# The first modulation rows of a two-block transformer kernel: sixteen and ten places for weight pieces, four PSUM banks, and the context's rows ahead of the latent's

**Profile.** The page is one execution under the profiler, slowest core; times in us unless marked ns, Lnnn a source line. Parts: engine busy times, 40 slices in busy tenths (PEclk is TensorE's granted clock), DMA queues, the critical chain, the costliest instruction groups (busy, mean ns, idle before and its releaser), DMA issues. The chain is left out here.

```text
span 3713.3 us, 28692 instructions
## 1 busy us (share of the span) xinstructions
PE 3000.1 (81%) x8793; PEld 1565.7 (42%) x8793; DVE 2459.4 (66%) x5372; ACT 783.1 (21%) x1881; POOL 943.4 (25%) x842
## 2 busy tenths in 40 slices
PE   6898978599989779978778777877799787778776
PEld 1344447367533447735446222322244462223222
DVE  2345638699767758855756999666603459997665
ACT  1112122323222343312632111000112211110000
POOL 0000000222222123323321444433200014344332
PEclk8899978799999789999889999999999899999999
DMA  6666822699989569988766999999821169999998
GB/s 228 219 229 208 278 85 89 221 393 351 351 311 383 192 225 369 416 327 316 284 220 228 388 388 386 416 422 421 346 80 51 63 225 389 391 384 415 421 422 344
DMA packets 212970, 1102.21 MB, mean 297 GB/s; under 512 B 25076, under 2 KB 25408, under 8 KB 114512
## 3 DMA queue, kind: packets, MB, share of 16 engines
q0 software_dynamic: 114512, 818.87, 55.6%
q1 hardware_dynamic: 97168, 280.91, 21.1%
q10 hardware_dynamic: 1136, 0.61, 0.1%
HBM read 1099.18 MB, written 1.05 MB: 296 GB/s over the span
## 5 line engine op out<-in xcount | busy, mean ns | idle before, releaser
L2133 PE MATMUL PS<-AR 128*128 128x512 f32 x2456 | 1207.3, 637 | 403.5 <-DVE AR L2175 336.2
L2232 POOL DMA_INDIRECT AR<-in_uv,AR x768 | 868.1, 1130 | 1669.8 <-PE PS L2133 1088.1
L2180 DVE CUSTOM_DVE_ANT_0 AR<-AR 128x1024 f32<-128x1024 f32 x768 | 935.6, 1220 | 324.8 <-DMA AR<-in_uv,AR 323.9
L2133 PEld LDWEIGHTS PS<-AR 128*128 128x128 f32 x2456 | 471.5, 201 | 1091.5 <-DVE AR L2175 527.2
L776 PE MATMUL PS<-AR 128*128 128x512 f32 (+4 forms) x1176 | 504.4, 581 | 30.0 <-DMA AR<-in_w_in 15.8
L2145 ACT ACTIVATE AR<-AR 128x2 f32<-128x2 f32 x384 | 78.1, 203 | 1531.3 <-DVE AR L2180 1525.6
L776 PEld LDWEIGHTS PS<-AR 128*128 128x128 f32 x1176 | 221.2, 201 | 291.3 <-issue 248.7
L1077 PE MATMUL PS<-AR 128*128 128x256 f32 x1408 | 313.8, 381 | 3.0 <-DMA AR<-in_w_up_act 2.2
L1077 PEld LDWEIGHTS PS<-AR 128*128 128x128 f32 x1408 | 266.2, 191 | 62.1 <-issue 19.1
L349 DVE SCALAR_TENSOR_TENSOR AR<-AR,CC 128x512 f32<-128x512 f32 x280 | 212.8, 760 | 69.8 <-DMA AR<-in_w_mod 38.0
L2175 DVE TENSOR_SCALAR AR<-C,AR 128x128 f32<-128x128 f32 x512 | 156.6, 379 | 73.8 <-DVE AR L2180 57.6
(11 more groups left out here) (226 smaller groups left out, 2556.4 us busy)
## 6 DMA issues: line engine op xcount, KB each, us to landing
AR<-in_w_ada SPq DMA_DIRECT2D x160, 256.0 KB, 6.3
AR<-in_w_in SPq DMA_DIRECT2D x56, 512.0 KB, 5.5
AR<-in_w_mod SPq DMA_DIRECT2D x48, 512.0 KB, 5.1
AR<-in_w_mod SPq DMA_DIRECT2D x96, 256.0 KB, 4.5
AR<-in_peer_w_q SPq DMA_DIRECT2D x48, 512.0 KB, 3.3
AR<-in_w_up_act SPq DMA_DIRECT2D x44, 512.0 KB, 9.3
AR<-in_w_up_lin SPq DMA_DIRECT2D x44, 512.0 KB, 9.2
AR<-in_w_down SPq DMA_DIRECT2D x44, 512.0 KB, 9.7
```

What stands on the lines that cost most here:

```text
L2133: ins = pe.eng.matmul(acc[i][hh], e.dg(x), e.buf(x)[:, 1024 + 512 * hh:1536 + 512 * hh], start=(x == e.on[False][i][0]), stop=(x == e.on[F ...
L2180: v.eng.tensor_tensor_reduce(e.buf(x)[:, 0:1024], e.buf(x)[:, 0:1024], norm2(e).H[e.tiles[x // 128]], 1.0, 0.0, ALU.mult, ALU.add, DT[x // ...
L2232: g.eng.indirect_dma_start(e.buf(x), None, D["uv"][e.l], bass.IndirectOffsetOnAxis(ap=idx_at(x // 16, x % 16, 1), axis=0)).then_inc(*land. ...
```

**Timings so far.**

| what | us |
| --- | --- |
| median of 3 runs (lowest, highest) | 3715.44 (3713.74, 3718.95) |
| profiled execution, span | 3713.3 |
| PE busy | 3000.1 (81%) |
| DVE busy | 2459.4 (66%) |
| ACT busy | 783.1 (21%) |
| POOL busy | 943.4 (25%) |
| in the first 10 us of the span: PE busy | 0.00 |
| in 20 to 30 us: PE busy, DVE busy, ACT busy | 0.53, 3.91, 2.00 |
| in 50 to 60 us: PE busy, DVE busy, ACT busy | 6.95, 0.95, 0.00 |
| in 90 to 100 us: PE busy, DVE busy, ACT busy | 3.78, 5.17, 3.78 |

**Computes.**

```python
def first_block(x, c, ...):
    for l in range(2):
        mod = c_act @ w_ada[l] + b_ada[l]          # c_act = silu(c), 1024 -> 6 * 1024
        sh_m, sc_m, gt_m, sh_f, sc_f, gt_f = jnp.split(mod[:, None, :], N_MOD, axis=-1)
        h = rms_norm(x, g_pre_mix[l]) * (1.0 + sc_m) + sh_m
        y = token_mixer(h, w_in[l], ...)
        ...

def second_block(x, c, ctx, c_ctx, ...):
    for i in range(DEPTH):
        mod_l = [m[:, None, :] for m in jnp.split(jax.nn.silu(c) @ w_mod[i] + b_mod[i], 6, axis=-1)]
        mod_c = jnp.split(jax.nn.silu(c_ctx) @ w_mod[i] + b_mod[i], 6, axis=-1)
        nl = modulate(rmsnorm(hl, norm1_g[i]), mod_l[0], mod_l[1])
        nc = modulate(rmsnorm(hc, norm1_g[i]), mod_c[0], mod_c[1])
        ...
```

**Patch.** The context's 16 pieces each get a place of their own (`WIDE_C`: twelve in the area `sl`, four in the shared `raw` places), and the first block's 16 go round ten places (`WIDE_L`, in the areas `big` and `ht`). The matmuls of the stage go round four PSUM banks (`EARLY`) instead of one. Every engine does all of the context's half rows first and then all of the first block's. The order of the loads on SyncE is: the context's first four pieces, `ctx`, the other twelve, eight of the first block's, `x`, the other eight. `keep1`, which uses a place in `sl` later, now waits for the context's rows to be finished.

```diff
@@ -180,6 +180,8 @@
         ACS = [BIG[:, 512 * i:512 * i + 512] for i in range(2)]
         ACM = [area("acc")[:, 512 * i:512 * i + 512] for i in range(2)]
         FOUR = [0, 1, 2, 3]
+        WIDE_C = [SL[:, 1024 * i:1024 * i + 1024] for i in range(12)] + [RAW[:, 1024 * i:1024 * i + 1024] for i in range(4)]
+        WIDE_L = [BIG[:, 1024 * i:1024 * i + 1024] for i in range(1, 7)] + [HTt[:, 1024 * i:1024 * i + 1024] for i in range(4)]
 
         class Turned:
 
@@ -214,6 +216,7 @@
         turns = {}
         MAIN, SIDE, LINES, TURNS = (0, 1, 2, 3, 4, 5, 6), (7,), (0, 1, 2, 3), (4, 5, 6)
         FIRST, SIX, PAIR = {0: (0, 1, 2, 3), 1: (0, 1, 2, 3, 4)}, (0, 1, 2, 3, 4, 5), (6, 7)
+        EARLY = (4, 5, 6, 7)
         BESIDE, SUMS = (4, 5, 6), (5, 6)
         chunks = []
         raw_at = {}
@@ -265,8 +268,9 @@
         class Mods:
 
 
-            def __init__(self, key, w, row0, jobs, accs, frees, guard=(), every=1, own=()):
-                self.own, self.named = own, "own"
+            def __init__(self, key, w, row0, jobs, accs, frees, guard=(), every=1, own=(), wide=()):
+                self.own, self.named, self.wide = own, "own", wide
+                self.ring = EARLY if wide else SIDE
                 self.key, self.row0, self.jobs, self.accs = key, row0, jobs, accs
                 self.w = w
                 self.frees, self.guard, self.every = frees, list(guard), every
@@ -293,6 +297,8 @@
                                 sp.eng.dma_start(self.own[i], self.w[r, kh, :, 512 * c:512 * c + 512]).then_inc(
                                     *land.landed(f"{self.named}{i}", "raw", self.key, j, hh, kh, c))
                                 place[i] = ("piece", self.key, j, hh, kh, c)
+                        elif self.wide:
+                            self.fetch_wide(sp, j, hh, kh)
                         else:
                             load(sp, ("raw", self.key, j, hh, kh), self.w[r, kh].rearrange("p (c n) -> p c n", c=2),
                                  2, 512, [("piece", self.key, j, hh, kh)])
@@ -302,10 +308,22 @@
             def nth(self, j, hh, kh, c):
                 return 8 * [h[:2] for h in self.halves].index((j, hh)) + 2 * kh + c
 
+            def fetch_wide(self, sp, j, hh, kh):
+                i, n = self.nth(j, hh, kh, 0) // 2, len(self.wide)
+                if i >= n:
+                    sp.wait_ge(("piece", self.key, *self.halves[(i - n) // 4][:2], (i - n) % 4))
+                sp.eng.dma_start(view(self.wide[i % n], 0, 2, 512), self.w[2 * j + hh, kh].rearrange(
+                    "p (c n) -> p c n", c=2)).then_inc(*land.landed(f"{self.key}w{i % n}", "raw", self.key, j, hh, kh))
+
+            def pair_of(self, j, hh, kh):
+                if self.wide:
+                    return view(self.wide[self.nth(j, hh, kh, 0) // 2 % len(self.wide)], 0, 2, 512)
+                return raw_view(2, 512, "raw", self.key, j, hh, kh)
+
             def columns(self, j, hh, kh, c):
                 if self.own:
                     return self.own[self.nth(j, hh, kh, c) % len(self.own)]
-                return raw_view(2, 512, "raw", self.key, j, hh, kh)[:, c, :]
+                return self.pair_of(j, hh, kh)[:, c, :]
 
             def pool(self, g):
                 for j, hh, outs in self.halves:
@@ -378,7 +396,7 @@
                     if held:
                         bk = psum(*key)
                     else:
-                        bk = bank(pe, SIDE, *key)
+                        bk = bank(pe, self.ring, *key)
                         pe.wait_ge(("piece", self.key, j, hh, 3, 1) if self.own else ("piece", self.key, j, hh, 3), ("acc", self.key, j, hh, n)
                                    if n < len(outs) - 1 else None)
                         pe.eng.matmul(bk, cst("one"), self.accs[self.where(q, n)], start=True, stop=False)
@@ -413,9 +431,9 @@
 
 
 
-            def __init__(self, key, w, row0, jobs, frees, guard=()):
+            def __init__(self, key, w, row0, jobs, frees, guard=(), wide=()):
                 Mods.__init__(self, key, w, row0, [(j, [(2, dst, kind, gain)]) for j, dst, kind, gain in jobs], None,
-                              frees, guard)
+                              frees, guard, wide=wide)
                 self.count = len(self.halves) + 1
 
             def finished(self):
@@ -438,8 +456,11 @@
                 j, hh, outs = self.halves[q]
                 r = 2 * j + hh
                 for kh in range(4):
-                    load(sp, ("raw", self.key, j, hh, kh), self.w[r, kh].rearrange("p (c n) -> p c n", c=2), 2, 512,
-                         [("pair", self.key, j, hh, kh)])
+                    if self.wide:
+                        self.fetch_wide(sp, j, hh, kh)
+                    else:
+                        load(sp, ("raw", self.key, j, hh, kh), self.w[r, kh].rearrange("p (c n) -> p c n", c=2), 2, 512,
+                             [("pair", self.key, j, hh, kh)])
 
             def sp(self, sp):
                 return self.each(sp, self.fetch, lambda *_: None)
@@ -456,11 +477,11 @@
 
             def sums(self, pe, q):
                 j, hh, outs = self.halves[q]
-                bk = bank(pe, SIDE, "pair", self.key, j, hh)
+                bk = bank(pe, self.ring, "pair", self.key, j, hh)
                 pe.wait_ge(("silu",))
                 for kh in range(4):
                     pe.wait_ge(("raw", self.key, j, hh, kh))
-                    wt = raw_view(2, 512, "raw", self.key, j, hh, kh)
+                    wt = self.pair_of(j, hh, kh)
                     for c in range(2):
                         kc = 2 * kh + c
                         ins = pe.eng.matmul(bk[0:2, :], CC[:, 8 + kc:17 + kc:8], wt[:, c, :], start=(kc == 0), stop=False)
@@ -471,7 +492,7 @@
 
             def spread_out(self, pe, q):
                 j, hh, outs = self.halves[q]
-                bk = bank(pe, SIDE, "mod", self.key, j, hh, 0)
+                bk = bank(pe, self.ring, "mod", self.key, j, hh, 0)
                 pe.wait_ge(("ev", "pair", self.key, j, hh))
                 pe.eng.matmul(bk, ident[0:2, 1:2].to_broadcast([2, 128]), self.row(q), start=True, stop=True).then_inc(
                     *pe.done("mm", "mod", self.key, j, hh, 0))
@@ -844,23 +865,23 @@
                 pass
 
         def first_rows(lane):
-
-            a, b = mods_of["c", 1].steps(lane), mods_of["start"].steps(lane)
-            for _ in range(5):
-                next(a)
-                for _ in range(4):
-                    next(b, None)
-                yield
+            through(mods_of["c", 1].steps(lane))
+            through(mods_of["start"].steps(lane))
 
         def start_sp(sp):
             for i, n in enumerate(("c", "c_2", "c_ctx_2")):
                 sp.eng.dma_start(view(CC, 0, 4, 8)[:, i, :], D[n].rearrange("(p c) -> p c", c=8)).then_inc(
                     *land.landed(f"cc{i}", "cc", i))
-            rows = first_rows(sp)
+            rows = mods_of["c", 1].steps(sp)
             next(rows)
             sp.eng.dma_start(Xt[:, 2:4, :], D["ctx_2"].rearrange("(t p) d -> p t d", p=128)).then_inc(
                 *land.landed("ctx", "x", "ctx"))
-            next(rows)
+            through(rows)
+            for kh in range(4):
+                raw_by[kh] = [("pair", "mod0c1", 0, 1, kh)]
+            rows = mods_of["start"].steps(sp)
+            for _ in range(8):
+                next(rows)
             sp.eng.dma_start(Xt[:, 0:2, :], D["x"].rearrange("(t p) d -> p t d", p=128)).then_inc(
                 *land.landed("x", "x", "in"))
             through(rows)
@@ -885,24 +906,24 @@
             a.eng.activation(sm(24, "sg"), CC[:, 0:24], ACT.Sigmoid).then_inc(*a.done("sg"))
             a.wait_ge(("consts",))
             norm_of["e", "c", 1].squares(a)
-            through(first_rows(a))
+            first_rows(a)
 
         def start_dve(v):
             v.eng.memset(dum, 1.0).then_inc(*v.done())
             v.eng.memset(eps, EPS).then_inc(*v.done("eps"))
             v.wait_ge(v.last, ("sg",), [("cc", i) for i in range(3)])
             v.eng.tensor_tensor(CC[:, 0:24], CC[:, 0:24], sm(24, "sg"), ALU.mult).then_inc(*v.done("silu"))
-            through(first_rows(v))
+            first_rows(v)
             v.wait_ge(("consts",))
             v.wait_ge(v.last, ("mm", "wc"))
             v.eng.tensor_copy(WC[:, 0:188], psum("wc")[:, 0:188]).then_inc(*v.done("ev", "wc"))
 
         def start_pool(g):
-            through(first_rows(g))
+            first_rows(g)
 
         def start_pe(pe):
             pe.wait_ge(("consts",), [("br", i) for i in range(4)])
-            through(first_rows(pe))
+            first_rows(pe)
             bk = bank(pe, BESIDE, "wc")
             pe.wait_ge([("wc", j) for j in range(11)])
             for j in range(11):
@@ -939,9 +960,9 @@
             return {1: (1, "scale", D["g_pre_mix"][l]), 0: (0, "shift", None), 2: (2, "gate", D["g_post_mix"][l]),
```

(10 more changed lines are left out.)

**Forecast.** The prediction saw the first 90 us as a chain of hand-overs with no engine full. Ending that stage at 76 us instead of 89.8 saves 14 us, giving 3701.5 us, range 3694 to 3710.

**After the run.** The edit hardly moved the run time (-0.4%).

| what | before | after |
| --- | --- | --- |
| median of six executions each, us | 3718.09 | 3704.31 |
| lowest and highest, us | 3713.74, 3720.99 | 3699.21, 3712.17 |
| profiled execution, span, us | 3713.3 | 3706.9 |
| PE, DVE busy in the span, us | 3000.1, 2459.4 | 3006.5, 2459.2 |
| last row copy of the first stage ends, us | 89.78 | 78.27 |

The changed kernel is faster: the ratio of its times to those of the kernel before is 0.996, with a 95% interval of 0.9947 to 0.9974. The medians differ by 13.8 us. The rows that come behind the context's are those of the first block (`w_ada`).

The account below looks back on a forecast made before the run.

Parts of the forecast that it names:

- ACT's squares, which wait for `ctx`, hold up its copy of the context's first half row, and the early load of `ctx` frees it.: First stage: ACT waited 18.64 us for `ctx` before squares at 27.94, first row copy behind them; now `ctx` is issued early.
- PE is done with the context's rows at 51 to 57 us.: First stage, PE: nearly unbroken context work from 10.3 us, together 47, ending near 57, or near 51 at the higher clock.
- the 35.7 of before: PE's sums for the context's rows in the first stage, counted as 35.7 us of the 47.
- The loads let DVE begin near 37 us, at 341 GB/s.: First stage: DVE begins `w_ada` once its pieces land; the loads ahead take 33 us at 341 GB/s, so near 37.
- the 11.4 MB that were reckoned ahead of the first block's pieces: First-stage loads: context's 8.4 MB and some 3 MB of `ctx`, constants and gains, taking 33 us.
- Seven pieces in 11 us, then a wait for PE until 53 to 59.: First stage, DVE: seven `w_ada` pieces, 11 us at 751 ns an operation, then waiting for PE until 53 to 59.
- Nine more pieces, two evictions and the last matmuls: 14, 1.4 and 4 us.: End of the first stage after DVE's wait: these three terms end it at 73 to 79 us in place of 89.8.
- Stage end at 76 us, 14 us saved, all kept.: First stage: end taken as 76 us from 73 to 79, saving 14; what follows should only move forward.
- The other side: Slower case: delayed first loads, longer DVE waits, lower clock; stage 2 us later, 2 more behind it, 3720 us; chance 0.03.

**Why the prediction was right.**

The main cause: the first stage ends 11.5 us earlier (78.27 in place of 89.78 us), because its loads run ahead in places of their own, PE no longer stops and waits until its one PSUM bank is emptied, and `ctx` is loaded early. Places and banks are each needed for most of it. With everything else changed but the four shared places put back, the stage ended at 85.48 us; with everything changed but a single PSUM bank, at 85.42: each undoes 7.2 of the 11.5 us. Against the kernel before, with its rows in turn, the early load of `ctx` alone brought 6.5 us, the places alone 8.0 (5.9 of them by the `ctx` that they let through earlier), and the banks alone 2.1, which is within the spread of single traces. Places and banks together brought 23.9, which is 13.8 more than their two gains added. The third part of the change, the context's rows first, works against them: with places and banks kept and the order put back the stage ended at 65.91 us, and the whole kernel at 0.9946 of the kernel before (0.9931 to 0.9961), where the change had 0.996 (0.9947 to 0.9974).

The steps of the prediction, one by one:

- *ACT's squares, which wait for `ctx`, hold up its copy of the context's first half row, and the early load of `ctx` frees it.* True: the copy came at 21.25 us instead of 30.95. Moving only that load in the kernel before brought the copy to 20.95 us and ended the stage 6.5 us earlier, so this is a gain that needs neither places nor banks. How much of the 11.5 us it is beside them was not measured.
- *PE is done with the context's rows at 51 to 57 us.* It was at 54.2. The sums took 32.5 us, not the 35.7 of before, since they ran nearly unbroken and more of them at the granted clock of 1.00.
- *The loads let DVE begin near 37 us, at 341 GB/s.* The time is close and the reason is another, so the close figure is partly luck. The queue moved 410 GB/s. At that rate the 11.4 MB that were reckoned ahead of the first block's pieces take 28 us in place of 33, an estimate from the two numbers. DVE began at 35.19, with no wait, right behind the eviction (the read out of PSUM) of the context's second half row (34.47 to 35.16), for which it had waited 10.61 us for PE. With a single bank, where that eviction ended at 34.55, DVE began at 34.59. So PE and the order of DVE's program set this start, and not the pieces. The loads were not issued at once either: the context's sixteen left SyncE between 2.13 and 17.78 us.
- *Seven pieces in 11 us, then a wait for PE until 53 to 59.* The pieces took 10.5 us and the wait ended at 58.32, near the late end of the range. The two first-block matmul pairs that end it took 4.15 us (2.08 and 2.07) at the lower clock; the range lies 2 us behind PE's end (51 to 57), so it allowed them only about 2.
- *Nine more pieces, two evictions and the last matmuls: 14, 1.4 and 4 us.* 19.4 in all; measured from 58.32 to 78.27, 19.95.
- *Stage end at 76 us, 14 us saved, all kept.* The end was 78.27, 11.5 us saved. The term of the sum that was sized too small is the low-clock reduction at the hand-over from the context to the first block: 4.15 us where about 2 were allowed. The medians differ by 13.8 us, close to the 14 forecast, but the interval of the ratio (10 to 20 us) holds 11.5 as well: that the whole came so close is partly luck of the medians. The kernel took 3704.31 us, 2.8 above the 3701.5 forecast, and 2.65 of that is the kernel before, whose median was 3718.09 beside the changed one and 3715.44 when the forecast was made.
- *The other side: the long queue delays the first pieces and small transfers, the strict order leaves DVE waiting, the later stages meet a lower clock.* The queue did no harm. PE began at 10.42 us instead of 10.30. `ctx` landed 11.9 us after its issue instead of 7.9, but it was issued at 4.57 us instead of 19.99; and in the kernel with only `ctx` moved, where no load was issued behind it until 14.11 us, it took 12.3, so the twelve pieces behind it did not slow it down. The wait for PE did happen: 12.67 us before the first block's first reduction. With the order put back the longest such wait was 7.17 us, each reduction took 1.13 us for two matmuls in place of 2.08, and the stage ended 12.4 us earlier. The prediction priced what the stage would take and did not ask what it would take without that wait. Of the later stages no run here singles out the clock.

What ties the places and the banks together differs with the order of the rows. In turn, with four places and four banks, PE stops for pieces (6.17 and 2.61 us before its third and fourth sums); with many places and one bank it stops for evictions (0.69 to 1.18 us each), and the sixteen matmuls behind such a stop took 8.48 to 9.76 us, where those with both changes took 7.03 in the third and fourth sums. With the context first, four places do not slow PE (its context rows end at 53.7 us with them and at 54.2 without), they keep DVE without pieces until 49.08 us; and one bank slows PE, whose sums then took 8.73 to 10.00 us. Only with both changed and the rows in turn, among these eight kernels, was PE busy for all of 30 to 60 us, and DVE's multiply-adds, about 24 us, hid beside it.

On the clock, the Trainium skill, "TensorE: Matmul & The Clock Gate", Part 1, says that the array's default state is throttled and that activity releases it. The traces agree in this: the granted clock was 1.00 (2.4 GHz) in 40 to 60 us of the kernel with places, banks and the rows in turn, where PE was busy 10.00 of each 10 us, and 0.50 (1.2 GHz) in 60 to 70 us of the changed kernel, where it was busy 6.68 and idle in holes of 2.4 to 2.7 us while it waited for DVE. At the start the figure in the windows is not to be relied on. It stands at 1.00 in 0 to 20 us of every kernel, though PE did nothing in the first 10; but the weight loads of the changed kernel's opening sums came 0.85 us apart until 15.5 us and 0.43 apart from 16.2, so its first matmuls ran at the lower clock all the same, as the page has it.

**What to carry to other kernels.**

A stage in which several limits of the same size take turns gives little to each single cure (8.0 us for the places alone, at most 2.1 for the banks alone) and much to both together (23.9): when a single cure disappoints, look at what the engine waits for now before it is dropped. Buffers let loads run ahead, but a strict order of two independent streams on engines that run in program order can give half of that back (12.4 of 23.9 us), since DVE, which needs one short result of PE, must wait for the whole of the first stream. Before adding buffers, look for a load that stands in program order behind a wait it does not need: moving one such load brought 6.5 us by itself.

**What the runs showed of the hardware.**

A short stop right ahead of a group of matmuls went with slower matmuls. Over all traces, ten groups of sixteen began behind a stop for an eviction (0.69 to 3.75 us), and they took 8.48 to 10.00 us, none less. Ten groups followed with no stop behind the matmul that spreads a half row over the partitions: six took 7.03 us, the other four 8.37 to 9.34. That lower clock follows from the stop itself is likely, but not shown, as groups with the same matmuls and stops ahead of them differ too: the second and third groups took 8.62 and 7.03 us in the changed kernel, and 7.03 and 8.70 with the four places put back. Nor do equal busy times go with equal clocks: with a single bank PE was busy 9.28 of the 10 us from 50 to 60 at a granted clock of 0.81, and in the changed kernel 9.23 from 40 to 50 at 1.00.

The same matmuls of the same program part also start at different speed. The sixteen that open the stage took 8.38 us in one kernel and 9.89 in another, each behind 10 us without any; in the first, the weight loads came 0.43 us apart from 13.2 us on, in the changed kernel (9.78 us) only from 16.2.

SyncE's issues slow down to the pace of the data when many loads are under way. The four first loads of 512 KB were issued in 2.40 us; the later twelve took 12.57 us and the eight after them 10.21, in the changed kernel, none of which waited for a place:

```profile
2.13 2.40 SPq L315 DMA_DIRECT2D AR<-in_w_mod  x4
...
5.21 12.57 SPq L315 DMA_DIRECT2D AR<-in_w_mod  x12
...
17.83 10.21 SPq L315 DMA_DIRECT2D AR<-in_w_ada  x8
```

10.21 us for eight is 1.28 us each, which is 524 kB at 410 GB/s. The loads of this stretch landed 15.3 us after their issue (median of `w_ada`); at 410 GB/s that is 6.3 MB or twelve loads in flight, an estimate from those two numbers. So, by that estimate, not all of the 26 places can be filling at once. How long a load takes depends on those ahead of it: `ctx` landed 7.9 us after its issue in the kernel before, 11.9 behind the first four pieces, and 14.9 behind eight. The Trainium skill, "DMA: Bandwidth & Descriptors", in the section on queues, rings and completion order, says that each DMA engine consumes the descriptors of a ring in order. The traces fit this: with `ctx` issued behind eight pieces instead of four it took 3.0 us longer from issue to landing, and ACT's squares began at 21.89 us instead of 16.59.
